# Input tile in halves, new tile places, split key norms and a reordered last product in a one-layer encoder on 8 cores

**Profiler page.** The page is one execution under the profiler, slowest core; times in us unless marked ns, Lnnn a source line. Parts: engine busy times, 40 slices in busy tenths (PEclk is TensorE's granted clock), DMA queues, the critical chain, the costliest instruction groups (busy, mean ns, idle before and its releaser), DMA issues.

```text
span 455.1 us, 7633 instructions; the slowest of 8 cores (452.9 to 455.1 us)
## 1 busy us (share of the span) xinstructions
PE 448.8 (99%) x2970; PEld 400.2 (88%) x2970; DVE 272.1 (60%) x505; ACT 240.3 (53%) x416; POOL 25.7 (6%) x36
## 2 busy tenths in 40 slices
PE   9899999999999999999999999999999999999996
PEld 8688888888888897999887888998999999999995
DVE  2493435578787968434274665763334766766775
ACT  3781453989879757223354635454044545434553
POOL 0020002022020620000000000000000000000000
PEclk9899999999999999999999999999999999999999
DMA  7795043310202210142044252499599999999911
GB/s 211 221 263 177 1 100 111 114 48 0 94 1 93 94 46 2 48 136 98 1 136 143 92 186 111 150 290 349 177 296 336 344 340 314 338 333 347 302 55 46
DMA packets 22459, 74.46 MB, mean 164 GB/s; under 512 B 2552, under 2 KB 4104, under 8 KB 22424
## 3 DMA queue, kind: packets, MB, share of 16 engines
q1 hardware_dynamic: 19408, 67.57, 45.5%
q10 hardware_dynamic: 3016, 6.40, 4.3%
HBM read 73.41 MB, written 0.56 MB: 163 GB/s over the span
## 4 chain that ended last, share of the span: by engine, by line
PE 94%; DMA 2%; DVE 2%; issue 1%; ACT 1%; SPq 0%; ACTq 0%
PE scores L461 16%; PE project L461 16%; PE project L489 7%; PE project L491 7%; PE project L490 7%; PE turn_and_values L880 5%; PE project L466 4%; PE project L468 4%; PE project L467 4%; PE turn_and_values L577 3%; PE scores L563 3%; PE scores L466 2%; PE scores L467 2%; PE scores L468 2%; DMA raw<-in_xt 2%; PE turn_and_values L543 2%
## 5 line engine op out<-in xcount | busy, mean ns | idle before, releaser
L1289 ACT ACTIVATE prob<-stage,cols 128x128 f32<-128x128 f32 x44 | 19.4, 487 | 51.4 <-DVE stage L1714 51.4
L489 PE MATMUL project<-x_split,ring_h 128*128 128x512 f32 x112 | 46.0, 411 | 0.0
L491 PE MATMUL project<-x_split,ring_l 128*128 128x512 f32 x112 | 44.2, 394 | 0.0
L490 PE MATMUL project<-x_split,ring_h 128*128 128x512 f32 x112 | 44.1, 394 | 0.0
L466 PE MATMUL project<-ring_h,x_split 128*128 128x256 f32 (+2 forms) x112 | 33.9, 302 | 1.9 <-DVE x_split L1337 1.9
L468 PE MATMUL project<-ring_h,x_split 128*128 128x256 f32 (+2 forms) x112 | 33.5, 299 | 0.0
L467 PE MATMUL project<-ring_l,x_split 128*128 128x256 f32 (+2 forms) x112 | 33.4, 298 | 0.0
L461 PEld LDWEIGHTS project<-own_x_scaled,raw 128*128 128x128 f32 x256 | 30.1, 190 | 2.9 <-DVE prob L1499 1.7
L461 PE MATMUL project<-own_x_scaled,raw 128*128 128x130 f32 x256 | 31.2, 276 | 0.0
L989 ACT ACTIVATE k_split<-stage 64x512 fp32r<-64x512 f32 x32 | 20.1, 629 | 14.8 <-DVE stage L1382 8.6
L1396 DVE TENSOR_TENSOR k_split<-stage,k_split 64x512 fp32r<-64x512 f32 x32 | 22.0, 686 | 7.0 <-ACT k_split L989 6.3
(11 more groups left out here) (277 smaller groups left out, 1084.3 us busy)
## 6 DMA issues: line engine op xcount, KB each, us to landing
raw<-in_wall SPq DMA_DIRECT2D x64, 512.0 KB, 8.5
raw_x<-in_wall SPq DMA_DIRECT2D x50, 512.0 KB, 14.5
raw<-in_xt SPq DMA_DIRECT2D x5, 512.0 KB, 5.5
raw<-neg_cum_forget ACTq DMA_DIRECT2D x4, 512.0 KB, 4.9
cum<-neg_cum_forget ACTq DMA_DIRECT2D x4, 512.0 KB, 5.3
attn_out<-in_wall SPq DMA_DIRECT2D x4, 512.0 KB, 13.6
cum<-in_wall SPq DMA_DIRECT2D x3, 512.0 KB, 14.8
raw<-in_xt ACTq DMA_DIRECT2D x3, 256.0 KB, 4.2
```

The lines of the kernel that those rows point to most:

```text
L489: pe.matmul(pjb[c], hi[:, kt, :], xh, start=kt == 0, stop=False)
L490: pe.matmul(pjb[c], hi[:, kt, :], xl, start=False, stop=False)
L491: mm = pe.matmul(pjb[c], lo[:, kt, :], xh, start=False, stop=kt == KT - 1)
```

**Old kernel.**

| what | before |
|---|---|
| time, median of 3 | 458.46 us (457.57 to 458.62) |
| the profiled execution | 456.93 us |
| its span, slowest core | 455.1 us |
| spans of the 8 cores | 452.9 to 455.1 us |
| TensorE (PE) busy | 448.8 us (99%) |
| VectorE (DVE) busy | 272.1 us (60%) |
| ScalarE (ACT) busy | 240.3 us (53%) |
| GpSimd (POOL) busy | 25.7 us (6%) |

**Task.**

```python
h = rms_norm(x, g_mix); proj = h @ w_in          # 1024 x 1024 by 1024 x 5128
q_fx = rms_norm(q_fx, g_q); k_fx = rms_norm(k_fx, g_k)   # heads of 64
y_sb = merge(stick_breaking_attention(q_sb, k_sb, v_sb)) @ w_o_sb
y_fx = merge(forgetting_attention(q_fx, k_fx, v_fx, log_f)) @ w_o_fox
mixed = sigmoid(g_A) * y_sb + sigmoid(g_B) * y_fx
x = x + mixed @ w_out
h = rms_norm(x, g_ffn)
gate, val = causal_depthwise_conv(h @ w_up, conv_w, conv_b)   # 2 x 2816
x = x + (silu(gate) * val) @ w_down
```

**Change tried.** The second x tile is split in two halves of 512 columns like the first, with signals of its own, and the products of its first four token blocks wait for the first half only. The first weight half goes first in its queue, and the small load of gains moves to ScalarE's queue. Of the 20 products of ones, 12 run at once, 4 when the first x half is there, 4 when the first weight half is there. The tiles in on-chip memory are laid out in another order, so that split tiles start at one place modulo 256. The key norms of the last three pairs multiply high and low parts of the squares, kept in a weight tile that is free then, instead of plain float32; ScalarE and VectorE get an operation each for it, and their orders around it move. The last down tile multiplies its high part by both parts of the activation first and its low part last, and that low part is split after the activation's product.

```diff
-WARM = 20
+WARM = 12
-SPARE = 16
+SPARE = 32
+NORM_RING = {PAIRS + 1: HOME[WIDX["v", FX, 3]][1], PAIRS + 2: HOME[WIDX["k", PAIRS + 1]][1], PAIRS + 3: HOME[WIDX["k", PAIRS + 2]][1]}
...
-        ring_wide = [W + 4 * H * (j in FORGET_RINGS) for j in range(RING)]
-        ring_h = [sb(f"ring_h{j}", [P, ring_wide[j]], F32R) for j in range(RING)]
-        ring_l = [sb(f"ring_l{j}", [P, ring_wide[j]], F32R) for j in range(RING)]
-        x_scaled = sb("own_x_scaled", [P, KT, T])
+        ring_h, ring_l = {narrow: ring_tile("ring_h", narrow)}, {narrow: ring_tile("ring_l", narrow)}
...
+        pth = sb("halo_prob_turned", [P, TB, 2, HALO * H], F32R)
         pt_t = sb("prob_turned", [P, 2 * KT * T], F32R)
...
+        ring_h[wide0] = ring_tile("ring_h", wide0)
+        cols = sb("cols", [P, NCOLS])
+        ring_l[wide0] = ring_tile("ring_l", wide0)
+        x_scaled = sb("own_x_scaled", [P, KT, T])
         rms_t = sb("token_scale", [P, KT * T])
+        ring_h[wide1] = ring_tile("ring_h", wide1)
...
+        ring_l[wide1] = ring_tile("ring_l", wide1)
...
-            sp.dma_start(cols[:, 0:KT], cols_in[:, 0:KT]).then_inc(gain_in, 16)
             sp.dma_start(first[:, 0:HALF], wall[0][:, 0:HALF]).then_inc(first_w_in, 16)
...
+                if p == PAIRS:
+                    pe.matmul(norm_bank(p)[c], head_ones, norm[:, 0:HALF], start=True, stop=True).then_inc(k_norm, 1)
+                    return
+                pe.wait_ge(k_sq_low, 2 * (p - PAIRS - 1) + c + 1)
+                hi, lo = norm_ring(p)
+                pe.matmul(norm_bank(p)[c], hi[:, HALF:HALF + P], hi[:, 0:HALF], start=True, stop=False)
+                pe.matmul(norm_bank(p)[c], hi[:, HALF:HALF + P], lo[:, 0:HALF], start=False, stop=True).then_inc(k_norm, 1)
...
+            fill(WARM)
+            pe.wait_ge(first_x_in, 16)
+            fill(4)
+            pe.wait_ge(first_w_in, 16)
+            fill(4)
...
-                pe.wait_ge(*low_done(ITEM_OF_X[kt]))
                 split_ready(pe, kt // 2)
+                if kt == 1:
+                    pe.wait_ge(second_x_low, 1)
+                else:
+                    pe.wait_ge(*low_done(ITEM_OF_X[kt]))
                 for t in range(TB - 1):
+                    if kt == 1 and t == 4:
+                        pe.wait_ge(*low_done(SECOND_X))
...
+            def last_down():
...
+                for half in halves:
+                    for s in range(2):
+                        pe.matmul(tv[:, half], act_t[:, FT - 1, s, :], hi[:, half], start=False, stop=False)
+                split_ready(pe, w)
+                for c, half in enumerate(halves):
+                    mm = pe.matmul(tv[:, half], act_t[:, FT - 1, 0, :], lo[:, half], start=False, stop=True)
+                    mm.then_inc((half_done, w_used)[c], 1)
...
+                if p > PAIRS:
+                    hi = norm_ring(p)[0]
+                    if c == 0:
+                        act.wait_ge(w_used, NORM_RING_FREE[p] + 1)
+                        act.activation(hi[:, HALF:HALF + P], head_ones, ACT.Copy)
+                    else:
+                        act.wait_ge(k_norm, n)
+                    act.activation(hi[:, 0:HALF], stage[c], ACT.Square)
                 act.activation(norm[:, 0:HALF], stage[c], ACT.Square).then_inc(k_sq, 1)
...
+            act.dma_start(cols[:, 0:KT], cols_in[:, 0:KT]).then_inc(gain_in, 16)
...
+            act.activation(xhl[:, 1, 0, 0:HALF], raw[RAW[SECOND_X]][:, 0:HALF], ACT.Copy, scale=cols[:, CG_MIX + 1:CG_MIX + 2]).then_inc(second_x_high, 1)
...
+                k_square(p, 1)
+                turn_out(b)
                 if p + 1 < 2 * PAIRS:
                     high_through("k", p + 1)
-                k_square(p, 1)
-                turn_out(b)
...
+            def k_square_low(p, c):
+                hi, lo = norm_ring(p)
+                dve.wait_ge(k_sq, 2 * (p - PAIRS) + c + 1)
+                dve.tensor_tensor(lo[:, 0:HALF], norm[:, 0:HALF], hi[:, 0:HALF].bitcast(F32), ALU.subtract).then_inc(k_sq_low, 1)
...
+                k_square_low(p, 0)
                 turn_out(a)
                 k_normal(p, 0)
-                k_out(p, 0)
+                k_out(p, 0, [0])
                 k_full(p, 1)
+                k_out(p, 0, [1])
+                k_square_low(p, 1)
+                gate(g)
+                turn_out(b)
                 head_out(a)
-                turn_out(b, [0])
-                gate(g)
-                turn_out(b, [1])
...
-                low_to(tail_items(f))
+                if f < FT - 1:
+                    low_to(tail_items(f))
```

More of the change, by code:

```diff
@@ L122 @@
 FORGET_RINGS = [HOME[w][1] for w in FORGET_W]
+NORM_RING = {PAIRS + 1: HOME[WIDX["v", FX, 3]][1], PAIRS + 2: HOME[WIDX["k", PAIRS + 1]][1], PAIRS + 3: HOME[WIDX["k", PAIRS + 2]][1]}
+NORM_RING_FREE = {PAIRS + 1: WIDX["v", FX, 3], PAIRS + 2: WIDX["k", PAIRS + 1], PAIRS + 3: WIDX["k", PAIRS + 2]}
 LATE_RAW = {}
@@ L175, in build, with ring_tile @@
         raw = [sb(f"raw{j}", [P, W])[:] for j in range(RAWS)]
-        ring_wide = [W + 4 * H * (j in FORGET_RINGS) for j in range(RING)]
-        ring_h = [sb(f"ring_h{j}", [P, ring_wide[j]], F32R) for j in range(RING)]
-        ring_l = [sb(f"ring_l{j}", [P, ring_wide[j]], F32R) for j in range(RING)]
-        x_scaled = sb("own_x_scaled", [P, KT, T])
+        def ring_tile(name, j):
+            return sb(f"{name}{j}", [P, W + 4 * H * (j in FORGET_RINGS)], F32R)
+        narrow, wide0, wide1 = [j for j in range(RING) if j not in FORGET_RINGS] + FORGET_RINGS
+        ring_h, ring_l = {narrow: ring_tile("ring_h", narrow)}, {narrow: ring_tile("ring_l", narrow)}
         v_t = sb("v_split", [P, TB * H * 2 * HD], F32R)
@@ L188, in build @@
         qhl = q_t[:].rearrange("p (m e s t) -> p m e s t", m=PAIRS, e=2, s=2)
-        pth = sb("halo_prob_turned", [P, TB, 2, HALO * H], F32R)
+        ring_h[wide0] = ring_tile("ring_h", wide0)
+        cols = sb("cols", [P, NCOLS])
+        ring_l[wide0] = ring_tile("ring_l", wide0)
+        x_scaled = sb("own_x_scaled", [P, KT, T])
         rms_t = sb("token_scale", [P, KT * T])
+        ring_h[wide1] = ring_tile("ring_h", wide1)
         rms = rms_t[:, 0:S]
@@ L212, in build @@
         rown = sb("own_scale", [P, T])
-        cols = sb("cols", [P, NCOLS])
         small = sb("small", [P, 4 + TB + 4 * H])
@@ L266, in build @@
         gain_in, first_x_in, first_x_high, first_x_low = sem("gain_in"), sem("first_x_in"), sem("first_x_high"), sem("first_x_low")
-        first_w_in, first_w_high, first_w_low, second_x_in = sem("first_w_in"), sem("first_w_high"), sem("first_w_low"), sem("second_x_in")
+        first_w_in, first_w_high, first_w_low = sem("first_w_in"), sem("first_w_high"), sem("first_w_low")
+        second_x_in, second_x_high, second_x_low = sem("second_x_in"), sem("second_x_high"), sem("second_x_low")
         cols_sem, mats_sem, masks_sem, pad_sem = sem("cols_in"), sem("mats_in"), sem("masks_in"), sem("pad_in")
@@ L279, in build @@
         cum_in = [sem("cum_in0"), sem("cum_in1")]
+        k_sq_low = sem("k_sq_low")
         k_half, k_staged, k_sq, k_norm, k_ln, k_inv, k_normed, k_high, k_low = (sem(n) for n in (
@@ L307, in parts, with norm_ring @@
             return late_h[j][:], late_l[j][:]
+        def norm_ring(p):
+            j = NORM_RING[p]
+            return ring_h[j], ring_l[j]
         def forget_parts(w):
@@ L500, in keys_norm @@
                     pe.wait_ge(pt_low, 2 * H - 2)
-                pe.matmul(norm_bank(p)[c], head_ones, norm[:, 0:HALF], start=True, stop=True).then_inc(k_norm, 1)
+                if p == PAIRS:
[5 more added lines that the diff above has]
+                pe.matmul(norm_bank(p)[c], hi[:, HALF:HALF + P], lo[:, 0:HALF], start=False, stop=True).then_inc(k_norm, 1)
             def queries_norm():
@@ L651, in _, with fill @@
             pe.wait_ge(ones_set, 1)
-            for n in range(WARM):
-                pe.matmul(pv[:, 0:P], ones[:], ones[:], start=True, stop=True)
+            def fill(n):
+                for _ in range(n):
+                    pe.matmul(pv[:, 0:P], ones[:], ones[:], start=True, stop=True)
+            fill(WARM)
[3 more added lines that the diff above has]
+            fill(4)
             pe.wait_ge(first_x_high, 1)
@@ L879, in down @@
                     for s, t in ((0, hi), (0, lo), (1, hi)):
-                        mm = pe.matmul(tv[:, half], act_t[:, f, s, :], t[:, half], start=False, stop=f == FT - 1 and s == 1)
-                    if f == FT - 1 and c == 0:
-                        mm.then_inc(half_done, 1)
+                        mm = pe.matmul(tv[:, half], act_t[:, f, s, :], t[:, half], start=False, stop=False)
                 mm.then_inc(w_used, 1)
@@ L895, in _ @@
             pe.matmul(out_bank[0][:, 0:T], ones[:], sq2[2], start=True, stop=True).then_inc(ss2, 1)
+            def last_down():
+                w = WIDX["down", FT - 1]
+                hi, lo = parts(w)
+                pe.wait_ge(w_high, HIGH_COUNT[ITEM_OF_W[w]])
```

(18 more changed lines are left out.)

**Outcome.** Run time went down by 1.2%.

The kernel after takes 452.76 us (median of 4, 452.52 to 453.72) against 458.54 us before in the same comparison: a ratio of 0.9882, 95% interval 0.9856 to 0.9908, or 5.8 us less. A second comparison on another occasion gave 452.75 us (452.44 to 453.39) against 456.95 us, a ratio of 0.9916 (0.9889 to 0.9942), or 4.2 us less. The kernel after hardly moved between the two; the kernel before did.

The account below looks back on a forecast made before the run. The prediction took TensorE, busy for 99% of the span, to bound the kernel. Its terms, 0.9 + 0.8 + 2.4 - 0.5 + 0.3 = 3.9 us saved, gave 454.6 us, range 452.4 to 456.8.

Parts of the forecast that it names:

- The key norms: Last three pairs: split products in place of six plain float32 norms save 2.4 us on TensorE; added waits return 0.5 us.
- The prediction's way to a slower kernel: Three late pairs: delayed key splits and turned weights make TensorE wait 1.5 us or more each, clock falls; 460.2 us, chance 0.04.
- The places of the tiles: On-chip memory layout: moving the tiles was counted as zero, since no row was seen that it should change.
- The start: Second x tile in halves: 0.9 us of wait comes back, and 0.8 us more because slow matmuls may go.
- the slow matmuls: Start of the kernel: matmuls of 0.63 us each after the wait, 0.39 us later, may go, saving 0.8 us.
- the first half of the second x tile: Start of the kernel: this half should be ready near 12.6 us, where TensorE runs dry.
- the low part of the next weights: Start of the kernel: this split takes 1.23 us and should end near 18.3 us with the earlier half.
- The last product: End of the kernel: it no longer stands behind a 1.23 us split, and a 0.20 us wait shrinks; 0.3 us saved.

**Why the prediction was right in sum, and wrong in two of its terms.**

The forecast was 454.6 us, 3.9 us less than before, in a range of 452.4 to 456.8 us. Measured were 452.76 us, 5.8 us less, and in a second comparison 452.75 us, 4.2 us less. Direction and range held. That the sum came so near is in part luck: one term of about 1.4 us was put at zero, and another was put 1.0 us too high. The main cause of the gain is less work time on TensorE, in two parts: cheaper key norms (with them alone the kernel took 455.08 us against 457.58 us) and tiles at better places (with those alone 456.16 us against 457.58 us).

In what follows, the stretch is the time from the first product of the third x tile to the last product of the kernel. It is 430.5 to 430.6 us on the eight cores before, and 426.2 to 426.4 us after.

**The key norms: right in sum.** The prediction took 0.86 us for a plain float32 product and 0.46 us for two split ones, six times, 2.4 us, and charged 0.5 us of waits for the added square and subtraction: 1.9 us. With the norms alone the stretch shortened by 2.09 us on core 0. The parts lie otherwise than it said. In each of the three pairs the first norm stands between key products; there the float32 product cost 0.86 us and the two split ones 0.45 us, and the low squares were ready 0.6 us before TensorE came to them. The second stands between gate products (130 columns), and there TensorE started 0.28 us late, because the low squares came late; norm and gate products around it took 4.63 us before and 4.33 us after. So a pair saves 0.41 + 0.30 us. The prediction's way to a slower kernel, waits of 1.5 us or more in each late pair, did not come: 0.28 us in each. Its 460.2 us for that case holds 1.1 us beyond 454.6 us and three such waits, for a clock that falls again; no row gives that size.

**The places of the tiles: wrong, counted as zero.** This was the larger failed step. The prediction said of the new places "I see no row that it should change". No row of the page shows it, for the cost is in the interval between products. With the places alone the interval of the 512-wide products that join a weight tile and an x tile went from 232 to 227 ns at the median, and the stretch shortened by 1.49 us; the 256-wide ones got 2 ns slower, 118 to 120 ns. In the whole change, moving the x tiles by 128 bytes, so that they no longer start at the weights' place modulo 256, brought 232 ns back and lost 2.01 us of the stretch; that kernel took 455.42 us. Before, x started at 64 and the weights at 128 or 0 modulo 256, with the early weights that stand in the key tile at 192. Back-to-back spacing is the subject of the Trainium skill, page "TensorE: Matmul & The Clock Gate", section "Back-to-back issue gap", which gives N / 2.4 + 2.5 ns for an isolated product, 216 ns at N = 512, and 131 ns sustained. The traces agree with neither: 227 ns at the best places and 232 ns at the others, in unbroken streams at a granted clock of 1.00.

**The start: too much counted.** The prediction let the halves of the second x tile save 0.9 us, and 0.8 us more because the slow matmuls behind the wait might go: 1.7 us. The start alone measured 0.7 us less (456.88 against 457.58 us, between 0.2 and 2.0 us). Three steps were off.

- The prediction had the first half of the second x tile ready near 12.6 us, 0.7 us after its data landed, which is the high copy alone; the products wait for the low part too. On core 0 of the kernel after, they began at 13.87 us, 1.66 us after that copy began at 12.21 us.
- It had the low part of the next weights, for which the third tile waits, end near 18.3 us with the earlier half. On core 0 that ended at 19.28 us in the kernel after, against 18.89 us before, and so the third tile's products began at 19.34 us in place of 19.45 us, though the second tile's began at 13.87 us in place of 14.53 us.
- It gave no price to the move of the small load of gains. Behind the first x half in ScalarE's queue, that load released the first scaled copy only at 7.04 us on core 0. With it back at the head of the other queue the copy began at 4.02 us, and the third tile on the middle core at 18.3 us in place of 19.5 us.

The slow matmuls did not go away, but they cost less. Over the executions with the start alone, a core at full clock spans 454.0 us, where it spans 453.1 us before: 0.9 us slower. A core whose mean granted clock is 0.997 or lower spans 455.1 us, where it spans 456.05 us before: 0.95 us faster. The time is that of the slowest core, mostly one with the lower clock, and so the kernel gains. With the whole change such cores span 1.3 us more than the others, with the kernel before 2.95 and 2.25 us more in the two comparisons that list every core. Which core meets the lower clock differs from run to run. Which of the edits at the start made it cheaper was not taken apart.

**The last product: right, a little small.** Counted as 0.3 us. From the product ahead of the last down tile to the last product of all are 450.00 - 448.17 = 1.83 us before and 445.73 - 444.37 = 1.36 us after: 0.47 us. This edit did not run alone.

On core 0 the norms (2.09 us), the places (1.49 us) and the end (0.47 us) make 4.05 us of the 4.16 us by which the stretch shortened. What the times gained beyond that, 5.8 us in the first comparison, is not in this stretch. Over the executions that list every core, cores at full clock span 3.2 us less than before with the whole change (449.9 against 453.1 us), 1.0 us short of what the stretch gives, so their start is later, and those with the lower clock 4.6 us less (451.2 against 455.75 us), 0.3 us more than it gives. The rest of the 5.8 us is not located: the kernel before took 458.54 us there and 456.95 us in the second, so part of it is the spread of the kernel before.

**What to carry to other kernels.**

When TensorE is busy all the time, measure the distance between the starts of like matmuls, not only waits and durations: products whose median interval fell by 5 ns gave 2.1 us with the places alone, of which 1.49 us was left, mainly because narrower products grew slower; replacing all six float32 norms gave 2.09 us. Two inputs of a matmul that both start at 128 modulo 256 bytes were best here for 512 columns; try it, and check every group of products, for some did not gain and narrow ones went the other way. An added operation has to be checked at each of its places: the low squares were early in one half of a pair and late in the other. A start in which eight cores load at once is to be read on all of them and over several executions, for the slowest one sets the time, and an edit can slow the ordinary core while it speeds up the slowest.

**What the runs showed of the hardware that was not expected.**

- The 512-wide products with a weight tile and an x tile start every 227 ns when both inputs start at 128 modulo 256 bytes, and every 232 ns with the x tiles at 0 and the weights at 128, or x at 64 and the weights at 128, 0 or 192 (medians). The mechanism was not isolated, and no run had x and weights at one place other than 128.
- It is no rule for all products of 512 columns. In the down projection with both inputs at 128, those with a low weight part went from 233 to 228 ns, those with a high part by 1 ns only, from 233 to 232 ns (of the ring tiles). Keys with queries, at 128 and 0 in the kernel after, stayed at 232 to 233 ns.
- Products that read 256 columns went the other way with the same placing, from 118 to 120 ns (192 of them).
- After a plain float32 product of 512 columns the next key product's row is 0.79 us long in place of 0.39 us: part of the float32 product's 0.86 us shows in the row behind it.
- The granted clock fell to half (1.2 GHz) once on some cores in the first 20 us, after TensorE had waited: from 15.5 us after a wait of 1.87 us, from 10.9 us after one of 2.21 us, from 7.4 us within one of 2.38 us. Other cores waited 1.99 us (with the new places alone) and 2.61 us (with the gains first again) and kept 1.00.
- A 4 KB load landed 1.9 us (core 1) and 4.2 us (core 0) after its issue at the head of one queue, and 6.1 and 5.8 us behind a 256 KB load in the other.
